# Differential attention: value products of two query tiles side by side, with the values as the stationary operand

**Trace summary.** The page is one execution under the profiler, slowest core; times in us unless marked ns, Lnnn a source line. Parts: engine busy times, 40 slices in busy tenths (PEclk is TensorE's granted clock), DMA queues, the critical chain, the costliest instruction groups (busy, mean ns, idle before and its releaser), DMA issues. The chain is left out here.

```text
span 2115.9 us, 26393 instructions
## 1 busy us (share of the span) xinstructions
PE 1982.7 (94%) x11022; PEld 959.0 (45%) x11022; DVE 721.3 (34%) x1382; ACT 505.6 (24%) x999; POOL 187.6 (9%) x216
## 2 busy tenths in 40 slices
PE   5998999989999999999998989999898999898998
PEld 2656465545433333333334856655445333332332
DVE  2357552372431111111114366523624122221224
ACT  4146541452300000000004255524321100000002
POOL 1300000120011121211102000001100000000000
PEclk9999999999999999999999999999999999999999
DMA  9520303222289999999999123015418999999995
GB/s 350 142 80 1 140 1 143 96 105 94 85 343 402 394 398 397 393 401 393 399 390 311 56 80 140 1 48 191 158 66 342 396 408 408 409 409 409 409 409 234
DMA packets 164760, 530.66 MB, mean 251 GB/s; under 512 B 10969, under 2 KB 19491, under 8 KB 164643
## 3 DMA queue, kind: packets, MB, share of 16 engines
q1 hardware_dynamic: 149296, 489.49, 59.5%
q0 software_dynamic: 15120, 39.43, 6.0%
q10 hardware_dynamic: 226, 0.07, 0.0%
HBM read 507.98 MB, written 20.97 MB: 250 GB/s over the span
## 5 line engine op out<-in xcount | busy, mean ns | idle before, releaser
L3064 PE MATMUL ps<-ring,arena 128*64 128x512 f32 x1040 | 233.5, 600 | 11.7 <-DMA ring<-in_w_up 11.1
L2321 PE MATMUL ps<-arena,ring 128*128 128x256 f32 (+1 forms) x640 | 193.1, 463 | 2.6 <-DMA ring<-in_w_in 2.6
L3064 PE MATMUL ps<-arena 128*64 128x512 f32 x720 | 164.5, 603 | 11.2 <-DMA arena<-in_w_up 6.3
L2321 PEld LDWEIGHTS ps<-arena,ring 128*128 128x128 f32 x640 | 121.5, 191 | 74.8 <-issue 61.7
L3064 PEld LDWEIGHTS ps<-ring,arena 128*64 128x64 f32 x1040 | 74.9, 138 | 157.4 <-issue 156.0
L2890 PE MATMUL ps<-ring,arena 128*128 128x512 f32 x320 | 142.6, 600 | 0.6 <-ACT arena L1399 0.6
L2220 DVE TENSOR_TENSOR arena<-arena,ps 128x512 f32<-128x512 f32 x32 | 22.0, 688 | 321.8 <-ACT arena L1444 321.8
L3103 PE MATMUL ps<-ring,arena 128*64 128x512 f32 x496 | 112.7, 597 | 0.7 <-ACT arena L1462 0.7
L1444 ACT ACTIVATE arena<-ps 128x512 f32<-128x512 f32 x32 | 19.1, 597 | 373.2 <-PE ps L3064 373.2
L2190 DVE TENSOR_TENSOR arena<-arena,ps 128x512 f32<-128x512 f32 x112 | 70.6, 682 | 98.6 <-PE ps L3046 98.5
L3064 PEld LDWEIGHTS ps<-arena 128*64 128x64 f32 x720 | 52.7, 139 | 111.8 <-issue 111.8
(11 more groups left out here) (397 smaller groups left out, 2704.6 us busy)
## 6 DMA issues: line engine op xcount, KB each, us to landing
ring<-in_w_up SPq DMA_DIRECT2D x33, 2048.0 KB, 15.9
ring<-in_w_gate SPq DMA_DIRECT2D x32, 2048.0 KB, 20.8
ring<-in_w_down SPq DMA_DIRECT2D x31, 2048.0 KB, 22.9
ring<-in_ada_w SPq DMA_DIRECT2D x24, 2048.0 KB, 10.9
arena<-in_w_down SPq DMA_DIRECT2D x19, 2048.0 KB, 20.4
arena<-in_w_gate SPq DMA_DIRECT2D x18, 2048.0 KB, 20.5
arena<-in_w_up SPq DMA_DIRECT2D x12, 2048.0 KB, 13.6
ring<-in_w_in SPq DMA_DIRECT2D x6, 2048.0 KB, 13.7
```

The lines of the kernel that those rows point to most:

```text
L2321: ins = mm(o[0:n, c0:c1], w[:, k, col:col + n], hT[:, k, c0:c1], start=k == 0, stop=k == KD - 1)
L3064: ins = mm(px[0][hf * 64:hf * 64 + 64, col:col + 512], xl[e % 2][:, at:at + CAP_L], w[c][:, hf * 512:hf * 512 + 512], start=b + c == 0, st ...
```

**Timings so far.**

| | before |
|---|---|
| median of 3 runs | 2119.53 us (2113.89 to 2127.77) |
| profiled execution | 2117.72 us, span 2115.9 us |
| PE busy | 1982.7 us (94%) |
| PEld busy | 959.0 us (45%) |
| DVE busy | 721.3 us (34%) |
| ACT busy | 505.6 us (24%) |
| value products L2530 | 416 records, between 128.0 and 1299.8 us, in two stretches |

**Task.**

```python
def diff_attend(q1, q2, k1, k2, v):
    s1 = jnp.einsum('bqhd,bkhd->bhqk', q1, k1).astype(F32) * scale
    s2 = jnp.einsum('bqhd,bkhd->bhqk', q2, k2).astype(F32) * scale
    amap = jax.nn.softmax(s1, axis=-1) - lam * jax.nn.softmax(s2, axis=-1)
    o = jnp.einsum('bhqk,bkhd->bqhd', amap.astype(v.dtype), v)
    return rmsnorm(o, subln_w) * (1.0 - lambda_init)
...
out_l = over_query_blocks(lambda a1, a2: diff_attend(a1, a2, k1, k2, v), rp(q1l), rp(q2l))
if ctx_out:
    out_c = diff_attend(q1c, q2c, k1c, k2c, vc)
```

**Patch.** The value products of two units (2i and 2i+1) are made together. The values (128x64) are the stationary operand, and the turned probabilities (128 columns) stream; the two units write the two halves of the partitions of one PSUM tile. ScalarE copies the 128x128 result to SBUF, TensorE turns it back to token rows, and VectorE scales both units in one instruction. The value products stand in the even steps, the turn back in the odd ones; there are four buffers of turned probabilities in place of two, and eight sets of row sums in place of four.

```diff
@@ -214,8 +214,8 @@
     order += [("score", 1, 0), ("score", 1, 1)]
     for u in range(n):
         order += [("score", u + 2, m) for m in range(2)] * (u + 2 < n) + [("turn", u, 0)]
-        order += [("value", u - 1, 0)] * (u >= 1)
-    order.append(("value", n - 1, 0))
+        order += [("value" if u % 2 else "back", (u - 1) // 2, 0)] * (u >= 1)
+    order.append(("back", n // 2 - 1, 0))
     return {job: i for i, job in enumerate(order)}
 
 
@@ -573,7 +573,8 @@
         a2 = a1 + 4 * TOK + NT * 256
         rope_t = [ar(a2 + i * SEQ, SEQ) for i in range(2)]
         PD = [[ar(a2 + (2 * i + m) * TOK, TOK) for m in range(2)] for i in range(2)]
-        PT_d = [ar(a2 + (4 + i) * TOK, TOK) for i in range(2)]
+        PT_d = [ar(a2 + (4 + i) * TOK, TOK) for i in range(2)] + [ar(a1 + 4 * TOK - 1024, TOK), X[:, 5184:5184 + TOK]]
+        OT = [X[:, DH * TOK + i * P:DH * TOK + (i + 1) * P] for i in range(2)]
         KH = [ar(a2 + (6 + h) * TOK, TOK) for h in range(DH)]
         QH = [X[:, h * TOK:(h + 1) * TOK] for h in range(DH)]
         osq = ar(a1, NT * 256)
@@ -1175,6 +1176,12 @@
                     act.activation(view(DTV, t=NT)[:, t, :], home[:, MLA_COLS:MLA_COLS + 16], ACT.Copy)
                     act.activation(MT[t // 2][:, t % 2, :], home[:, 0:MLA_COLS], ACT.Copy).then_inc(S["mla_copied"], 1)
 
+                def pair_out(i):
+
+                    if i >= 2:
+                        act.wait_ge(*J.filled(unit("back", i - 2)))
+                    copy_out(OT[i % 2], J.tile(unit("value", i))[:, 0:P], unit("value", i))
+
                 map_exps(0)
                 rows_out(l, 1)
                 if l == 0:
@@ -1184,15 +1191,18 @@
                     if u + 2 < nu:
                         map_exps(u + 2)
                     nk = n_keys(q[u % nq])
-                    if u >= 2:
-                        act.wait_ge(*J.filled(unit("value", u - 2)))
-                    copy_out(PT_d[u % 2][:, 0:nk], J.tile(unit("turn", u))[:, 0:nk], unit("turn", u))
+                    if u >= 4:
+                        act.wait_ge(*J.filled(unit("value", u // 2 - 2)))
+                    copy_out(PT_d[u % 4][:, 0:nk], J.tile(unit("turn", u))[:, 0:nk], unit("turn", u))
+                    if u >= 2 and u % 2 == 0:
+                        pair_out(u // 2 - 1)
                     lp = latent_products(u, nu)
                     if lp is not None and lp[2] == KD:
                         latents_out(lp[0])
                     for i in range(2):
                         if u == latent_pair_steps(i, nu)[2]:
                             latent_norms(i)
+                pair_out(nu // 2 - 1)
                 latent_norms(2)
                 phase()
 
@@ -1662,25 +1672,27 @@
 
                 def diff_weigh(u):
 
-                    nk, c, r = n_keys(q[u % nq]), 2 * (u % 2), 2 * (u % 4)
+                    nk, c, r = n_keys(q[u % nq]), 2 * (u % 2), 2 * (u % 8)
                     for m in range(2):
                         dve.wait_ge(*J.freed(unit("score", u, m)))
-                    if u >= 4:
-                        dve.wait_ge(*J.freed(unit("value", u - 4)))
+                    if u >= 8:
+                        dve.wait_ge(*J.freed(unit("back", u // 2 - 4)))
                     dve.reciprocal(rcol[:, r:r + 2], esum[:, c:c + 2]).then_inc(dve_step, 1)
                     dve.wait_ge(*v.next(dve_step))
-                    dve.scalar_tensor_tensor(rcol[:, 8 + r:9 + r], esum[:, c:c + 1], lam[:, 135:136],
+                    dve.scalar_tensor_tensor(rcol[:, r + 1:r + 2], esum[:, c:c + 1], lam[:, 135:136],
                                              rcol[:, r + 1:r + 2], ALU.mult, ALU.mult).then_inc(dve_step, 1)
                     dve.wait_ge(*v.next(dve_step))
                     p1, p2 = PD[u % 2]
-                    dve.scalar_tensor_tensor(p1[:, 0:nk], p2[:, 0:nk], rcol[:, 8 + r:9 + r], p1[:, 0:nk],
+                    dve.scalar_tensor_tensor(p1[:, 0:nk], p2[:, 0:nk], rcol[:, r + 1:r + 2], p1[:, 0:nk],
                                              ALU.mult, ALU.add).then_inc(S["prob_ready"], 1)
 
-                def diff_finish(u):
-                    h, t, j = u // nq, q[u % nq], unit("value", u)
+                def pair_finish(i):
+                    u, j = 2 * i, unit("back", i)
+                    h, t = u // nq, q[u % nq]
                     dve.wait_ge(*J.filled(j))
-                    dve.tensor_scalar(matt[:, t, h * DV:(h + 1) * DV], J.tile(j)[:, 0:DV],
-                                      rcol[:, 2 * (u % 4):2 * (u % 4) + 1], None, ALU.mult).then_inc(*J.free(j))
+                    inv = view(rcol[:, 0:16], u=8)[:, u % 8:u % 8 + 2, 0:1]
+                    TT(matt[:, t:t + 2, h * DV:(h + 1) * DV], view(J.tile(j)[:, 0:P], b=2), inv.to_broadcast([P, 2, DV]),
+                       ALU.mult).then_inc(*J.free(j))
 
                 def latents_squared(i):
                     m2, s2 = MT[i], msq[:, 2 * i:2 * i + 2, :]
@@ -1716,18 +1728,18 @@
                         map_maxima(u + 2)
                     if u + 1 < nu:
                         diff_weigh(u + 1)
-                    if u >= 1 and u < nu:
-                        diff_finish(u - 1)
+                    if u >= 3 and u % 2:
+                        pair_finish((u - 3) // 2)
                     for i in range(3):
                         for k, step in ((0, latents_squared), (1, latents_summed), (3, latents_scaled)):
                             if u == latent_pair_steps(i, nu)[k]:
                                 step(i)
                                 if u == nu and k == 1:
-                                    diff_finish(nu - 1)
+                                    pair_finish(nu // 2 - 1)
                 phase()
 
 
-                dve.wait_ge(*J.freed(unit("value", nu - 1)))
+                dve.wait_ge(*J.freed(unit("back", nu // 2 - 1)))
                 TT(view(osq[:, 0:nq * 256], t=nq), matt[:, t0:NT, 0:256], matt[:, t0:NT, 0:256], ALU.mult).then_inc(dve_step, 1)
                 dve.wait_ge(*v.next(dve_step))
                 dve.tensor_reduce(ssum[:, 4 * t0:4 * NT], osq[:, 0:nq * 256].rearrange("p (a n) -> p a n", n=DV),
@@ -2522,14 +2534,21 @@
                             else:
                                 ins.then_inc(*J.fill(j))
 
-                def diff_values(u):
-                    h, j, n = u // nq, unit("value", u), n_keys(q[u % nq]) // P
-                    pe.wait_ge(*J.freed(unit("turn", u)))
+                def pair_values(i):
+
+                    h, j, n = 2 * i // nq, unit("value", i), n_keys(q[2 * i % nq]) // P
+                    for u in (2 * i, 2 * i + 1):
+                        pe.wait_ge(*J.freed(unit("turn", u)))
                     pe.wait_ge(*J.empty(j))
                     for k in range(n):
-                        ins = mm(J.tile(j)[:, 0:DV], PT_d[u % 2][:, k * P:(k + 1) * P], V[:, k, h * DV:(h + 1) * DV],
-                                 start=k == 0, stop=k == n - 1)
+                        for b in range(2):
+                            ins = mm(J.tile(j)[DV * b:DV * b + DV, 0:P], V[:, k, h * DV:(h + 1) * DV],
+                                     PT_d[(2 * i + b) % 4][:, k * P:(k + 1) * P], start=k == 0, stop=k == n - 1)
                     ins.then_inc(*J.fill(j))
+
+                def pair_turned_back(i):
+                    pe.wait_ge(*J.freed(unit("value", i)))
+                    turn_tile(unit("back", i), lambda k: OT[i % 2], 1)
 
                 def latent_part(u):
 
@@ -2555,11 +2574,16 @@
                         map_scores(u + 2)
                     pe.wait_ge(*w_.next(S["prob_ready"]))
                     turn_tile(unit("turn", u), lambda k: PD[u % 2][0][:, k * P:(k + 1) * P], n_keys(q[u % nq]) // P)
-                    if u >= 1:
-                        diff_values(u - 1)
+                    if u == 1:
+                        pe.wait_ge(*J.empty(unit("value", 0)))
+                    if u >= 2 and u % 2 == 0:
+                        pair_values(u // 2 - 1)
+                    if u >= 3 and u % 2:
+                        pair_turned_back((u - 3) // 2)
                     if latent_products(u, nu) is not None:
                         latent_part(u)
-                diff_values(nu - 1)
+                pair_values(nu // 2 - 1)
+                pair_turned_back(nu // 2 - 1)
                 pe.wait_ge(*w_.next(S["mla_copied"]))
 
 
```

**Predicted.** It took TensorE to bound layer 1 (4.24 us a unit) and the wait for score slots layer 0 (4.12 us). Terms of +1.5, about -3 and about 0.5 us per stage end were summed to -1 us: 2118 us, range 2108 to 2128.

**Outcome.** Change in run time: +0.27%.

| | before | after |
|---|---|---|
| median of 12 runs each | 2119.24 us (2113.89 to 2127.77) | 2124.73 us (2117.02 to 2132.57) |
| ratio after / before | | 1.0027, 95% interval 1.0014 to 1.0040 |
| span of the profiled execution | 2115.9 us | 2121.1 us |

A forecast was written before the change was run, and what follows sets the result against it.

The forecast's parts named there:

- The ring of scores, maxima and exponentials: In layer 0 the next scores wait 0.43 us for ScalarE's exponentials to free score slots, so a unit takes 4.12 us.
- Units of layer 0 bound by the ring stay as they are: Layer 0 attention units held at 4.12 us by waiting for score slots were to keep their time, unchanged.
- A pair of value products takes 1.60 us, the turn back 0.12 us, and about 15 us of TensorE's time are saved: In layer 1 a pair saves 0.86 us of TensorE; over 208 matmuls about 15 us of busy time.
- Seven pairs of layer 1 lose 0.2 us each, 1.5 us: Layer 1 even units need 4.55 us, odd ones are held at 4.12 us: 8.67 us a pair against 8.48 before.
- Odd units with three or four latent products give about 3 us back: The few odd attention units with three or four latent products were to save about 3 us.
- The end of each stage loses 0.5 us: Each attention stage's end gains a serial copy, turn and scaling, about 0.5 us each time.
- The sum is -1 us: All terms for the whole kernel together were put at -1 us, within the scatter of the runs.
- The other side: the saved 15 us come through: Units running ahead spread the saved TensorE work, so all 15 us reach the end: 2105 us, faster by less than 1%.

**Why the prediction was wrong.**

The main cause of the slower time is TensorE's clock in layer 0. The change makes all value products in every second step, so that in the other TensorE stands idle 1.66 us in place of 0.43 us ahead of the scores of a context unit (a query tile with 256 keys), and was busy 1.43 us in place of 2.57 us in the 3 us from 161 us on. Right behind it the granted clock falls to 0.50 for 3.4 us. The changed kernel has three such falls in layer 0 in each of its two profiles, and the kernel before has none at these places. Each fall costs 1.6 us, three of them 4.9 us of the 5.3 us that the stage of layer 0 grew. With throwaway matmuls put into the odd steps of layer 0 (five in most, one in the rest) all these falls were gone, the stage was 4.1 us shorter in the trace, and the kernel took 1.0008 of the time before (0.9998 to 1.0017), where the change as it is took 1.0027 (1.0014 to 1.0040) and, timed again, 1.0038 (1.0026 to 1.0050). The clock of the timed executions says the same: its mean over the whole kernel was 0.9826 before, 0.9798 and 0.9785 with the change, and 0.9829 with the odd steps filled.

The Trainium skill says, in "TensorE: Matmul & The Clock Gate", section "What's actually happening", that the gate in front of the array follows how busy TensorE has been recently. This trace agrees in part: 1.43 us busy of 3 ahead of a fall, 2.57 us at the same place before and 2.41 us with the odd steps filled, where there was none. But a thin step does not always lose the clock. Layer 0 has four such places: the first context scores of three heads (steps 4, 10 and 16, a step being one pass of the loop over units), and a wait of 1.85 us at the end of the stage. Each profile of the changed kernel has falls at three of them. The first profile has none in step 4 (also 1.43 us busy of 3), the second none at the end (1.15 us of 3). With the change in layer 0 alone all four had one. The runs don't show what decides it.

Point by point:

- *The ring of scores, maxima and exponentials bounds the steps of layer 0 at 4.12 us, whatever TensorE saves.* Right: 4.12 to 4.13 us a full step, before and after.
- *Units of layer 0 bound by the ring stay as they are.* This is the step that failed. It took TensorE's idle time in the ring as free. Two pairs of context steps grew from 5.5 to 7.3 us each, because the idle time ahead of them cost the clock behind them, where TensorE's work is what the step waits for. The cost of that idle time was a term put at nothing; it was 1.6 us a fall, 4.9 us in all. The range held the measured 2124.73 us, and the direction, 1 us faster, was wrong.
- *A pair of value products takes 1.60 us, the turn back 0.12 us, and about 15 us of TensorE's time are saved.* In layer 1 two side-by-side products mostly start 10 ns apart, and at full clock a pair took 1.46 us, the turn back 0.11 us. The page "TensorEngine Tiling (Array Packing)" of the Trainium skill names just this swap, with the narrow operand stationary and two column tiles, in its section "When to Use Tiling"; the trace agrees, with 1.46 us for what took 2 x 1.29 us before. The pair was 0.14 us shorter than forecast, but a gap of 0.10 us stands ahead of it (0.81 us from the turn's start to the pair, 0.71 us before), so an even step came out at 4.55 us all the same. TensorE's busy time sank by 9.6 us only, and that count holds the falls.
- *Seven pairs of layer 1 lose 0.2 us each, 1.5 us.* Right: most pairs took 8.72 us where they took 8.48, and steps 2 to 12 together lost 1.4 us.
- *Odd units with three or four latent products give about 3 us back.* The size came out, in part by luck. Step 1 of layer 0 gave 0.45 us (5.79 to 5.34 us), and the other odd steps with three products gave nothing, as the ring holds them too. Step 1 of layer 1 gave 2.96 us (9.31 to 6.35 us). Of these, 2.46 us are the value products that it no longer makes, which ran there at half clock; at full clock they take 1.29 us. The prediction did not reckon with half clock. The stretch was also shorter, 6.8 us and not 10.2 us.
- *The end of each stage loses 0.5 us.* About right in layer 0 (0.36 us in the second profile, which has no fall there), nothing in layer 1, where the wait for the copy out (0.43 us) is balanced by the products saved.
- *The sum is -1 us.* The terms as they stand, +1.5, -3 and 2 x 0.5, give -0.5 us. In the first profile layer 1 gained 1.56 us, layer 0 lost 5.33 us, and the rest of the kernel took 1.4 us more.
- *The other side: the saved 15 us come through.* Nothing of the kind: no full step became shorter than the ring's 4.12 us.

The rival cause is that what the change adds in series (the copy out, the turn back, the crowded even steps) costs the time. It explains the small part. The kernel with filled odd steps keeps all of it, and its stage of layer 0 was 1.2 us longer than before, not 5.3. In layer 1 it cost 1.4 us over steps 2 to 12, which step 1 outweighed: with the change in layer 1 alone, 8 of the 20 pairs, the time was 1.0000 of before, and with it in layer 0 alone 1.0034.

What stays open: why the stretch at half clock at the start of layer 1's stage is 6.8 us in all five profiles with paired units there, and 10.2 us in all three without. And why the code outside the two stages took 1.4 us more in the first profile of the changed kernel and 6.9 us more in the second. With half of the key blocks left out of layer 0's value products the kernel before had a fall of 10.2 us in its profile, which cost 3.0 us, and still took 0.9998 of its time, for the end of the stage was 1.8 us shorter. How the two add up in the timed executions without a profile is not shown.

**What to carry to other kernels.**

In the steps that a ring of other engines bounded, TensorE work taken away saved nothing, and it cost: look at how busy TensorE would be just ahead of the stretches in which it is the bound, and read the granted clock there, in the timed executions as well as in the profile. When work is made for two units at once, try spreading it over both steps. The same work halved over even and odd steps took layer 1's stage from 77.0 to 74.3 us, against 78.6 us before; of the 4.3 us to before, 3.7 lie ahead of step 3, where the half-clock stretch of layer 1 is, while of the 2.7 us to the bunched form 1.7 lie behind that point, at full clock. The kernel as a whole then took as long as before (1.0001, 0.9989 to 1.0013), as layer 0 still had a fall, of 6.8 us, in the profile.

**What the runs showed of the hardware.**

Half the clock for 3.4 us cost 1.6 us, close to half of 3.4, although the stage as a whole is bound by other engines: the fall came just where TensorE was the bound. The falls can lock to the loop. Three to four of them came 23.9 us apart, in three profiles of layer 0, the first of them in step 4 or in step 10. A head without a fall takes 22.2 us there (162.89 to 185.06 before), one with a fall 23.9 us (162.57 to 186.49 after).

A kernel with more TensorE work (the one with filled odd steps, ratio 1.0008) ran faster than the same kernel with less (1.0027 and 1.0038). The kernel before, with half the value work of a whole layer left out, had a lower mean clock (0.9805 beside 0.9825) and ran no faster at all.
